# Decoder layer on 8 cores: norms placed among other matmuls, attention with queries on partitions, another order of the feed-forwards

**Trace summary.** The page is one execution under the profiler, slowest core; times in us unless marked ns, Lnnn a source line. Parts: engine busy times, 40 slices in busy tenths (PEclk is TensorE's granted clock), DMA queues, the critical chain, the costliest instruction groups (busy, mean ns, idle before and its releaser), DMA issues.

```text
span 2057.6 us, 27492 instructions; the slowest of 8 cores (2055.2 to 2057.6 us)
## 1 busy us (share of the span) xinstructions
PE 1817.2 (88%) x8752; PEld 837.6 (41%) x8752; DVE 881.7 (43%) x1578; ACT 610.2 (30%) x1008; POOL 230.3 (11%) x478
## 2 busy tenths in 40 slices
PE   5989897998989997999988888979999868889796
PEld 2435443443435443443435343434444433334342
DVE  1244636224254525224244675441523557754415
ACT  1114323213133442313123344241221424442412
POOL 1101110111101111111101000111111100001010
PEclk9989998999999998999989999989999889999898
DMA  9978685999969557799977323959999552138592
GB/s 179 166 124 129 107 130 85 152 169 171 183 104 157 90 92 113 120 175 163 190 131 127 69 40 55 147 80 172 153 198 174 94 93 37 32 57 148 82 173 74
DMA packets 70953, 253.88 MB, mean 123 GB/s; under 512 B 7200, under 2 KB 11296, under 8 KB 70816
## 3 DMA queue, kind: packets, MB, share of 16 engines
q0 software_dynamic: 61760, 234.91, 70.3%
q1 hardware_dynamic: 9056, 17.22, 2.9%
HBM read 478.59 MB, written 8.39 MB: 237 GB/s over the span
## 4 chain that ended last, share of the span: by engine, by line
PE 79%; DVE 9%; issue 6%; ACT 4%; DMA 1%; DVEq 0%; ACTq 0%; POOL 0%; POOLq 0%
PE pb L282 63%; PE pb L301 5%; PE pb L385 3%; PE pb L476 2%; PE pb L452 2%; PE pb L478 2%; ACT PT L601 1%; DVE planes L737 1%; DVE xf L655 1%; DVE PT L794 1%; DVE acc L662 1%; PE pb L413 1%; DMA ring<-wpk 1%; PE pb L345 1%; ACT L556 1%
## 5 line engine op out<-in xcount | busy, mean ns | idle before, releaser
L282 PE MATMUL pb<-xb,ring 128*128 128x512 bf16 x4224 | 947.3, 382 | 38.8 <-DMA ring<-wpk 22.9
L282 PEld LDWEIGHTS pb<-xb,ring 128*128 128x128 bf16 x4224 | 413.7, 98 | 546.7 <-issue 67.3
L282 PE MATMUL pb<-hT,ring 128*128 128x512 bf16 x2176 | 476.8, 379 | 15.7 <-DVE hT L701 8.1
L861 POOL DMA_DIRECT2D ring<-wpk x400 | 211.7, 530 | 1455.7 <-PE pb L282 1118.8
L282 PEld LDWEIGHTS pb<-hT,ring 128*128 128x128 bf16 x2176 | 212.1, 98 | 275.3 <-issue 21.3
L701 DVE TENSOR_TENSOR hT<-scr,pb 128x512 bf16<-128x512 f32 x176 | 119.1, 687 | 468.6 <-PE pb L282 424.7
L601 ACT ACTIVATE PT<-pb 128x512 bf16<-128x512 f32 (+1 forms) x320 | 167.3, 533 | 261.4 <-PE pb L452 245.7
L578 ACT ACTIVATE scr<-pb 128x512 f32<-128x512 f32 x176 | 103.1, 598 | 410.4 <-PE pb L282 410.3
L301 PE MATMUL pb<-xb,ring 128*128 128x512 bf16 x384 | 101.7, 434 | 60.8 <-ACT xb L562 60.8
L655 DVE SCALAR_TENSOR_TENSOR xf<-pb,xf 128x512 f32<-128x512 f32 x96 | 66.2, 690 | 197.9 <-PE pb L282 197.9
L551 ACT ACTIVATE scr<-xf 128x512 f32<-128x512 f32 x84 | 53.1, 632 | 272.4 <-DVE xf L655 272.4
(11 more groups left out here) (66 smaller groups left out, 964.0 us busy)
## 6 DMA issues: line engine op xcount, KB each, us to landing
ring<-wpk POOLq DMA_DIRECT2D x304, 512.0 KB, 9.3
ring<-wpk POOLq DMA_DIRECT2D x64, 704.0 KB, 13.3
ring<-wpk POOLq DMA_DIRECT2D x32, 768.0 KB, 15.7
xf<-xT SPq DMA_DIRECT2D x4, 2048.0 KB, 34.1
outT<-xf SPq DMA_DIRECT2D x32, 256.0 KB, 9.6
xb<-xT POOLq DMA_DIRECT2D x4, 1024.0 KB, 18.9
cstf<-cst SPq DMA_DIRECT2D x1, 384.0 KB, 5.2
vecs<-vec SPq DMA_DIRECT2D x1, 48.0 KB, 1.9
```

The costliest lines, as they stand in the source:

```text
L282: ins = e.matmul(pbk[b][:, :], lhsT=ring[slot][:, k * stride + col0:k * stride + col0 + 128], rhs=rhs(k), start=(k == 0), stop=(k == nk - 1))
L861: e.dma_start(out=ring[slot][:, 0:SCH_F[p]], in_=src).then_inc(*landed("slot%d" % slot, gi))
```

**Timings so far.**

| what | value |
|---|---|
| time, median of 3 runs (lowest to highest) | 2060.88 us (2060.53 to 2063.43) |
| profiled execution, slowest core's span | 2057.6 us |
| spans of the 8 cores | 2055.2 to 2057.6 us |
| PE / DVE / ACT / POOL busy | 1817.2 / 881.7 / 610.2 / 230.3 us (88 / 43 / 30 / 11%) |
| mean granted TensorE clock | 0.959 of full speed |
| weight DMA queue | 234.91 MB, 70.3% of 16 engines |
| dense matmuls from `xb` (L282) | 4224 of 128x512, 947.3 us busy |
| chain of waits, largest share | PE 79%, DVE 9%, issue 6%, ACT 4% |
| 25 to 140 us (feed-forward) | PE 113.99 of 115.00 us, granted clock 1.00, DMA share 1.01 |
| 1100 to 1300 us | PE 170.97, DVE 118.40, ACT 71.87 of 200.00 us, clock 0.97 |

**Computes.**

```python
def one_layer(x):                                  # B=8, S=2048, D=1024, 8 heads of 128, DFF=2816
    x = layer_norm(ALPHA * x + 0.5 * swiglu(x, ffn1_w_up, ffn1_w_down), ln1_g, ln1_b)
    x = layer_norm(ALPHA * x + hybrid_mixer(x), ln2_g, ln2_b)
    return layer_norm(ALPHA * x + 0.5 * swiglu(x, ffn2_w_up, ffn2_w_down), ln3_g, ln3_b)

def swiglu(x, w_up, w_down):
    gate, up = split(x @ w_up, 2)                  # w_up: 1024 x 5632
    return (silu(gate) * up) @ w_down              # w_down: 2816 x 1024

def hybrid_mixer(x):
    q, k, v, h, g_b, g_c, gates = split(x @ w_in)  # 1024 x 8192
    # causal attention: a query sees its own block of 256 keys up to itself, and the
    # 3 past blocks whose mean key scores highest against it; softmax over both
    y_attn = moba_attention(q, k, v) @ w_proj_attn
    y_conv = (g_b * short_conv(g_c * h)) @ w_proj_conv      # depthwise, 3 positions, causal
    ga, gc = split(sigmoid(gates + b_gate), 2)
    return (ga * y_attn + gc * y_conv) @ w_out
```

**Patch.** All the work is laid out in one list of units (`PLAN`) that each engine walks through. The sums, scaling and rows of a norm (`LM`, `LR`, `LX`) are placed between units of another matmul stage, for eleven of the twelve norms; the last one stays at the end. The first feed-forward of the next tile runs beside the attention, with the convolution and the last norm of the tile before; for tile 3, which has no next tile, the second feed-forward of tile 2 takes that place. In the other tiles the second feed-forward runs by itself, ahead of the next tile's attention. `xb` is doubled, and rows of the first norm wait in HBM (`spill`) until they are needed.

The attention takes 128 queries at a time: scores with queries on partitions, the causal mask added by a 128-column matmul, a row maximum on VectorE, an exponential with the negative maximum (and, in tiles 2 and 3, the block's bias) that also sums, a scaling of the row, transpositions by TensorE into `pturn`, copies of these to SBUF, and the product with the values for two rows of 128 queries at a time. The matmuls against ones, the planes and their multiplications are gone. Sigmoid is written with tanh, and so is silu for four of the eight feed-forwards, with one more VectorE operation per block of 128 hidden features. Weights come in panels of 16 blocks into seven ring buffers; the first `xb` is loaded in quarters, behind the first panel.

```diff
+def tanh_form(t, w):
+
+    return (t, w) not in ((0, 1), (0, 2), (1, 2), (3, 2))
...
+def row_exps(t, s):
+
+    out = []
+    for p, (k0, n) in enumerate(row_pieces(t, s)):
+        if t < 2:
+            out.append((p, k0, n, 0))
+        else:
+            for k in range(k0, k0 + n, 256):
+                out.append((p, k, min(256, k0 + n - k), k // 256))
+    return out
...
+def with_norm(units, t, li, at, step):
+
+    pieces = {at: [("LM", t, li)], at + 1: [("LR", t, li)]}
+    for c in range(8):
+        pieces.setdefault(at + 2 + c * step, []).append(("LX", t, li, c))
+    out = []
+    for i, x in enumerate(units):
+        out += pieces.pop(i, []) + [x]
+    for i in sorted(pieces):
+        out += pieces[i]
...
+def fill_of(t):
+
+    convs = [("C", t, c, p) for c in range(8) for p in range(3)]
...
+    if t == 0:
+        return mixed(convs, ups(1, 1, 8)) + downs(1, 1)
+    if t == 3:
+        return mixed(convs, ups(2, 2)) + downs(2, 2, 0, 8 - HELD)
+    return with_norm(mixed(convs, ups(t + 1, 1)), t - 1, 2, 2, 2) + downs(t + 1, 1)
...
+    for r, (h, s) in enumerate(rows):
+        mine = []
+        while fill and (done < total * (r + 1) / len(rows) or fill[0][0][0] == "L"):
+            done += weight.pop(0)
+            mine.append(fill.pop(0))
+        row = (t, h, s)
+        two = len(row_pieces(t, s)) > 2
+        k = max(1, (len(mine) + 1) // 3)
+        A, B, C = mine[:k], mine[k:2 * k], mine[2 * k:]
+        out += [("S",) + row + (0,), ("S",) + row + (1,), ("RM",) + row + (0,)]
+        if p:
+            out += [("SC",) + p]
+        out += [("RM",) + row + (1,)]
+        out += A + pending + [("EX",) + row + (0,)]
+        pending = []
+        if p:
+            out += turned(p, 0)
+        out += B + [("EX",) + row + (1,)]
+        if p and len(turns_of(t, p[2])) > 1:
+            out += turned(p, 1)
+        out += C
+        if p:
+            pending = product(p)
+        p = row
...
+def plan():
+    out = stage_ffn(0, 1)
+    out += with_norm([("U", 1, 1, j, u) for j in range(8) for u in range(2)], 0, 0, 3, 1)
+    for t in range(NT):
+        kqv = [("K", t, h) for h in range(NH)] + [("Q", t, h) for h in range(NH)]
+        kqv += [("V", t, i, sp) for i in range(4) for sp in range(2)]
+        if t >= 2:
+            kqv.append(("GS", t))
+        if t > 0:
+            kqv = with_norm(kqv, t - 1, 1, 3, 2)
+        out += kqv
+        if t in (1, 2):
+            out += stage_ffn(t - 1, 2)
+        rows, last = stage_rows(t)
+        out += [("X", t)] + rows + [("X", None)]
+        gp = [(k, t, c, u) for (k, c, u) in GP_ORDER]
+        tail = []
+        for x in last:
+            tail += x + [gp.pop(0)]
+        if t < 3:
+            gp = with_norm(gp, t + 1, 0, 0, 2)
+        out += tail + gp
+        out += [("W", t, n) for n in range(8)]
+    out += with_norm([("D", 2, 2, n) for n in range(8 - HELD, 8)], 3, 1, 1, 0)
+    out += with_norm([x for x in stage_ffn(3, 2)], 2, 2, 4, 2)
+    out += [("LM", 3, 2), ("LR", 3, 2)] + [("LX", 3, 2, c) for c in range(8)]
+    return out
...
+                for i, c in enumerate(chunks):
+                    ins = e.transpose(pturn[:, i * 128:(i + 1) * 128], p[:, c * 128:(c + 1) * 128], identb[:])
...
+                n = row_chunks(t, 2 * j + 1)
+                for c in range(n):
+                    q0 = 128 if c == n - 1 else 0
+                    ins = e.matmul(pbk[b][:, q0:256], lhsT=VV[:, c, h * 128:(h + 1) * 128], rhs=PT[:, c, q0:256],
+                                   start=(c == 0), stop=(c == n - 1), skip_group_check=True)
...
-                    for sub in range(4):
-                        ins = e.matmul(pbk[6][:, sub * 128:(sub + 1) * 128],
-                                       lhsT=selb[:, sub * 8 + h, n:n + 1].to_broadcast([128, 128]),
-                                       rhs=identb[:], start=True, stop=True)
-                    ins.then_inc(*sig("mm", "P", t, h, n))
-
...
-                    e.matmul(pbk[bo][:, q0:T], lhsT=VV[:, kc, h * 128:(h + 1) * 128], rhs=PT[pi][:, q0:T],
-                             start=first, stop=last, skip_group_check=True)
-                    e.matmul(pbk[bd][:, q0:T], lhsT=onesb[:], rhs=PT[pi][:, q0:T],
-                             start=first, stop=last, skip_group_check=True).then_inc(*sig("mm", "PV", t, h, kc))
...
+                        e.matmul(pbk[b][:, n - 128:n], lhsT=identb[:], rhs=trineg[:], start=False, stop=True,
+                                 skip_group_check=True).then_inc(*sig("mm", *key))
...
+                    b = negm[r % 2][:, 0:1] if t < 2 else bias[r % 2][:, blk:blk + 1]
+                    e.activation(out=P[r % 2][:, k0:k0 + n], in_=pbk[bank_of["S", t, h, s, p]][:, c0:c0 + n], func=AF.Exp,
+                                 bias=b, scale=1.0, accum_out=den[r % 2][:, i:i + 1]).then_inc(*sig("expp", t, h, s, i))
...
-                    elif sel:
-                        e.wait_ge(*at("expp", t, h, kc))
-                        e.wait_ge(*at("plane", t, h, n))
-                        e.tensor_tensor(out=p[:, :], in0=p[:, :], in1=planes[:, n, :], op=ALU.mult).then_inc(*sig("mask", t, h, kc))
...
+                    if full:
+                        e.tensor_reduce(out=bm[i][:, b0:b0 + full], in_=pb[:, 0:full * 256].rearrange("p (a b) -> p a b", b=256),
+                                        axis=AX.X, op=ALU.max).then_inc(*sig("bmax", t, h, s, b0 + full - 1))
...
+                sel = blkb[:, s * 8 + h, 0:nb]
+                e.wait_ge(*at("bmax", t, h, s, nb - 1))
+                e.tensor_tensor(out=bmk[i][:, 0:nb], in0=bm[i][:, 0:nb], in1=sel, op=ALU.add).then_inc(*sig("negm", t, h, s, 0))
+                e.wait_ge(*at("negm", t, h, s, 0))
+                e.tensor_reduce(out=negm[i][:, 0:1], in_=bmk[i][:, 0:nb], axis=AX.X, op=ALU.max,
+                                negate=True).then_inc(*sig("negm", t, h, s, 1))
+                e.wait_ge(*at("negm", t, h, s, 1))
+                e.tensor_scalar(out=bias[i][:, 0:nb], in0=sel, scalar1=negm[i][:, 0:1], scalar2=None,
+                                op0=ALU.add).then_inc(*sig("bias", t, h, s))
...
+                    e.tensor_reduce(out=dsum[i][:, 0:1], in_=den[i][:, 0:n], axis=AX.X, op=ALU.add).then_inc(*sig("psc", t, h, s, "sum"))
+                    e.wait_ge(*at("psc", t, h, s, "sum"))
+                    total = dsum[i][:, 0:1]
+                e.reciprocal(out=dsum[i][:, 1:2], in_=total).then_inc(*sig("psc", t, h, s, "rec"))
+                e.wait_ge(*at("psc", t, h, s, "rec"))
+                w = 128 * row_chunks(t, s)
+                e.tensor_scalar(out=P[i][:, 0:w], in0=P[i][:, 0:w], scalar1=dsum[i][:, 1:2], scalar2=None,
+                                op0=ALU.mult).then_inc(*sig("psc", t, h, s))
...
+                e.tensor_copy(out=PT[:, 0:n, (s % 2) * 128:(s % 2) * 128 + 128],
+                              in_=pturn[:, 0:n * 128].rearrange("p (c q) -> p c q", q=128)).then_inc(*sig("td", t, h, s))
...
+                        e.scalar_tensor_tensor(out=tb[i][:], in0=tb[i][:], scalar=1.0, in1=pbk[bank_of["U", t, w, j, 0]][:, :],
+                                               op0=ALU.add, op1=ALU.mult).then_inc(*sig("gh", t, w, j))
...
+            for q in range(4):
+                if q == 0:
+                    feed(0)
+                e.dma_start(out=xb[0][:, 2 * q:2 * q + 2, :], in_=xTv[:, 2 * q:2 * q + 2, 0:T]).then_inc(*landed("xbq%d" % q))
...
+            def spill_out(t):
                 for c in range(8):
-                    e.wait_ge(*at("xfn", t, 2, c))
-                    e.dma_start(out=oTv[:, c, t * T:(t + 1) * T], in_=xf[:, c, :]).then_inc(*landed("st%d" % c, t))
+                    e.wait_ge(*at("xfn", t, 0, c))
+                    e.dma_start(out=spill[t][c], in_=norm_row(t, c)).then_inc(*landed("spw%d" % c, t))
+
+            def spill_in(t, after):
+                for c in range(8):
+                    e.wait_ge(*at("spw%d" % c, after))
+                    e.dma_start(out=xfc(t, 1, c), in_=spill[t][c]).then_inc(*landed("rl%d" % c, t))
+
```

More of the change, by code:

```diff
@@ new lines @@
+STAGES = ("U1", "D1", "K", "Q", "V", "C", "GP", "W", "U2", "D2")
+STAGE_BLOCKS = {"U1": 352, "D1": 176, "K": 64, "Q": 64, "V": 64, "C": 192, "GP": 256, "W": 64, "U2": 352, "D2": 176}
+STAGE_PANEL0 = {}
+_n = 0
+for _s in STAGES:
+    STAGE_PANEL0[_s] = _n
+    _n += STAGE_BLOCKS[_s] // 16
+PANELS = _n
+GP_ORDER = [("GA", 0, 0), ("GA", 0, 1)]
+for _c in range(8):
+    if _c + 1 < 8:
+        GP_ORDER += [("GA", _c + 1, 0), ("GA", _c + 1, 1)]
+    GP_ORDER += [("PP", _c, 0), ("PP", _c, 1)]
+GP_POS = {k: i for i, k in enumerate(GP_ORDER)}
@@ new lines, in row_exps, with score_halves, turns_of @@
+def row_exps(t, s):
[7 more added lines that the diff above has]
+    return out
+def score_halves(t, s):
+    n = len(row_pieces(t, s))
+    return range(0, min(2, n)), range(2, n)
+def turns_of(t, s):
+    n = row_chunks(t, s)
+    return [range(c, min(c + 8, n)) for c in range(0, n, 8)]
```

(232 more changed lines are left out.)

1175 lines of the change are left out of this document (519 added, 656 removed).

**After the run.** Slower: a run takes 3.0% more time than it did.

The changed kernel takes 2123.77 us (median of 4 runs, 2122.6 to 2125.27) against 2060.7 us before (median of 4 runs, one more than in the table above): a ratio of 1.0302, 95% interval 1.029 to 1.0314. It is 3.0% slower. Some executions of this program have the cores of one die at a lower granted clock; the ratios here leave these out, which is why a ratio can differ from that of two medians.

The account below looks back on a forecast made before the run. TensorE was taken to bound the kernel, busy for 1817 of 2058 us. From 2061 us, 295 saved, 124 of added TensorE work and 45 of new waits gave 1935; predicted 1930 us, between 1865 and 1990.

Parts of the forecast that it names:

- the term of new waits: Whole kernel: evenly loaded in-order engines won't overlap fully, so 45 us of new waits are added.
- 230 us of VectorE for tile 3: Attention of tile 3 with the fill: about 230 us of VectorE for 32 rows, as much as TensorE has there.
- The way the forecast named for a slower end: Attention rows: exposed chain of maximum, exponential, sum, scaling, transposition, about 270 us in place of 45, giving 2160 us; slower 0.08.
- 224 were forecast: Norm-fed dense matmuls: from 265 ns each down to the 224 ns of the other dense ones, saving 16 us.
- The hidden norms: Eleven of twelve norms hide behind other matmuls, removing waits for normed rows, sums and some 25 us at stage borders.
- waits for a norm's sums: TensorE in the norms: about 33 of the 35.5 us of waits for the sums were to go.
- waits for normed rows: TensorE after the norms: all 60.8 us of waits for normed rows were to go.
- The start: Kernel start: loading the first input in quarters saves perhaps 13 of the 22.9 us.
- added transpositions and mask matmuls: Attention on TensorE: 1088 transpositions and 128 mask matmuls of 128 columns, 102 ns each, add 124 us.
- The planes' waits: TensorE at the planes: 47.7 us of waits go, with 39.2 us of matmuls.

**Why the forecast was wrong.**

The forecast was 1930 us, from 1865 to 1990, and faster at 0.91; the time is 2123.8 us.

**The main cause.** The attention with queries on partitions costs more than the old one, and the place beside it that the feed-forward got doesn't make that up. The four attention stages with the feed-forward among them take 1021 us; the old attention, 463 us, and the same 1896 feed-forward matmuls apart, 421 us at the 0.222 us of a dense matmul before, together take 884. That is 137 us lost, against 73 us gained everywhere else. With the feed-forward moved out from among the rows (a row is 128 queries of one head), the kernel took 2271.3 us and the new attention with its convolution 747 us: the form of the attention is the cost, the mixing hides 147 us of it.

**What in the attention.** The largest part found is VectorE's time for the row maxima. Without them the kernel took 2021.4 us, 102 less. When reductions of the same size ran over a constant, with no wait before or behind them, it took 2099.3 us; when their waits were kept and the reductions left out, 2021.3 us. So 78 us come from 200 us of VectorE time, the reductions and the small operations behind them (busy 1085.6 against 885.3 us in these two runs), although in the changed kernel VectorE is busy for only 640 of the 1021 us of these stages. Its queue is in order: the scaling that TensorE's transpositions need, and the copy that frees their PSUM bank, stand behind the next row's maxima and behind work of the convolution and the feed-forward. In one row of tile 3 eight transpositions were done at 1713.06 us, and their copy began at 1714.99. TensorE's queue is in order as well: it ran eight matmuls meanwhile, then waited 1.04 us for the copy. The Trainium skill, "VectorE: DVE Perf Modes", section "Rules for kernel authors", says of a `tensor_reduce` on the hot path: "Expect 1× — it's the slowest DVE op." The traces agree on the 1×, the base rate, and not on the slowest: 512 fp32 scores take 683 ns, as long as the other fp32 PSUM passes of 512 here (683 to 691 ns), while the scaling, a bf16 pass in SBUF, does 2048 in 753 ns.

Without the maxima the four stages still take 926 us, 42 more than the 884. What makes these up is open. One candidate that no run took out is the tanh form of silu: for the feed-forward beside the rows it puts 88 more operations of 685 ns into VectorE's queue, 80 of them (54.8 us) in these stages, and over the whole span VectorE stands idle for 117 us ahead of them until ScalarE's tanh is there, with the rows' operations behind them in the queue.

**The step of the forecast that failed first** is the term of new waits, put at 45 us, a figure that it took from no row. It had the load right: 230 us of VectorE for tile 3 were forecast, about as much as TensorE's work, and 200 were measured, against 240 of TensorE. It took near-equal loads in one stage for near-complete overlap. The waits of TensorE on scaling, copies and exponentials are 164 us. By the forecast's terms TensorE's idle time was to fall from 240 to about 106 us; it rose to 277, while its busy time, 1845 us, is only 20 above the 1825 of the forecast's sum. So nearly all of the miss is waiting, and 119 us of it are this term.

The way the forecast named for a slower end, the row's chain left exposed, is near to what happened, at a smaller size: it put 3.2 us on each row of tiles 2 and 3 and 1 us on the others, and TensorE idles there for (299.8 - 244.2 + 297.9 - 240.3) / 64 = 1.8 us and, in tiles 0 and 1, 1.0 us a row. But it was given one chance in twelve, and it meant the length of the chain, where the runs show mostly time in VectorE's queue: the links of the maximum, to the scores and to the exponential, are 24 of its 102 us. The Trainium skill, "Perfetto Trace Analysis", section "Identifying the Most-Contended Engine", goes by the highest occupancy, but holds TensorE's matmul busy share to be no good measure of how near it is to its limit and takes MFU (not worked out here) and the busy share of its LDWEIGHTS instead. In these stages matmuls are busy for 83%, LDWEIGHTS for 41% (415 of 1021 us) and VectorE for 63%; by the last two one would look at VectorE, which agrees with the 78 us.

**Idle time comes with slower matmuls as well.** The dense matmuls of 512 columns are busy for 1583 us, 233 ns each, against 1526 us and 225 ns before; 224 were forecast. The granted clock has two levels in these traces, 2.4 and 1.2 GHz. Where TensorE does little it sits near the lower: in the norm between 142.1 and 152.4 us of the kernel before, busy for 2.88 of 10.30 us, the mean is 0.54 of full speed. With the rows alone, where TensorE idles for a third of the time, its mean in these stages is 0.79 to 0.86, with the feed-forward among them 0.93 to 0.98, in the old attention 0.96 to 1.00. Broken runs cost too: eight matmuls by themselves are busy for 1.89 us, 236 ns each, twenty-two in a row for 4.76 us, 216 ns each. By the trace's clock records 258 of the 6784 dense matmuls start at the lower level, 0.44 us each, against 140 before; that is some 26 of the 57 us, an estimate (118 more at about 0.22 us extra). The rest fits the broken runs, but no run separates the two.

**The hidden norms gained less than forecast.** About 33 of the 35.5 us of waits for a norm's sums were to go; 29.3 us stay in three norms, those of the mixer in tiles 0 to 2. Their rows were put out to HBM and come back late. The chain of waits around the one of tile 0 (start us, us, what: the reload, the sum of the reloaded row and the mixer's output, the norm's running sum, its matmuls against ones):

```profile
444.73 32.83 DMA xf<-spill
...
477.65 0.70 DVE xf L887
...
478.51 0.70 DVE acc L894
...
479.35 3.75 PE pb L538 x4
```

A reload of 256 KB took 29.4 us in the median of the 24 of tiles 0 to 2, beside the weights (DMA share 1.03 between 429 and 478 us), and 4.8 us in the 8 of tile 3 (0.71 between 1864 and 1873 us); that the weights are the reason wasn't tested. The waits for normed rows did fall as forecast in kind, from 60.8 to 14.7 us. The start gained little: the first matmul comes after 12.1 instead of 22.9 us, but further waits for the input's quarters and for weights follow, so that TensorE waits there for 14.1 + 5.7 = 19.8 us in all, 3 less than before, where 13 were forecast.

**What was right.** The added transpositions and mask matmuls were put at 124 us and measured 123.5, in part by luck: the transpositions took 87 ns each and the masks 228, where both were put at 102. The planes' waits are gone. Without the row maxima the kernel is 1.9% faster than before, so that part alone turns the sign; even then it is 91 us above the forecast.

**What to carry to other kernels.**

When work is moved to an engine that another one waits for, count what stands ahead of the awaited operation in its in-order queue, not the engine's busy share: VectorE at 63% was enough to hold TensorE. Whether another order in that queue helps, with the scaling and the copy ahead of the next row's maxima, wasn't run. A change of an attention's layout should be timed with nothing beside it before other work is placed there to fill its gaps, since the filling hides part of the loss. A norm is hidden only if its inputs are also there in time; here a reload from HBM during a dense stage was not. In this code a reload waits until the next tile's row has left the same buffer; whether a buffer of its own and an earlier issue mend this wasn't tried.

**What the runs showed of the hardware.**

Each exponential with a row sum is followed on ScalarE by a read of the accumulator of 203 to 216 ns on average, 109 us for 512 of them; with the row sums left out the kernel took about 2094 us, only 30 less. A maximum over scores in PSUM and one over a constant in SBUF take the same time, 642 and 636 ns on average for the same 208 pieces. Transpositions of 128 columns, up to eight back to back, come at 87 ns of busy time each, less than the 102 ns of the planes' matmuls.
